# A chunked scan solved through its two diagonal blocks, with unit keys and odd value products placed elsewhere

### What does this kernel compute?

```python
# first block, per head
lam = jnp.exp(jnp.sum(lq[0] * lq[1])) - jnp.exp(jnp.sum(lq[2] * lq[3])) + lam_init
...
prep_c = rwkv_prepare(rw_c, *rw_par)                 # the keys are scaled to unit length in here
S_c, y_c = wkv_bidir(S0, *prep_c[:6])
prep_l = rwkv_prepare(rw_l, *rw_par)
_, y_l = wkv_bidir(S_c, *prep_l[:6])
...
# second block, odd mixer, per block of queries
parts = [jnp.broadcast_to(sink_col, (b, kvh, g, tq, 1)), s_ctx]
...
p = jax.nn.softmax(jnp.concatenate(parts, axis=-1), axis=-1).astype(vc.dtype)
```

### What does the change do?

In the scan, the off-diagonal block is masked from the stack products into `Bo` on the block's own side, 64 partitions wide, in place of `Ao` from the diagonal products. U comes from three products: P X into a bank, its copy by ACT into `MA` (`near`), `Bo` times that into a second bank, its copy by ACT (`far`), and P times that added to the first bank, which is then read as before. The state's product for X is issued between levels 3 and 4. From step 5 on the stacks are issued after the diagonal products and the values' transposes.

Elsewhere, `unit_keys(2)` and `unit_keys(3)` are issued on DVE after the heads of the differential attention are normed, and the squares of the last keys one round earlier. The two exponentials of lambda are taken just ahead of that attention. In the odd mixer two of the four value products are issued after the first pair's scores; the barrier is replaced by a wait for the rotated keys; ACT takes a one-element exponential ahead of the attention; and the sink's term has a semaphore of its own, so that the first exponential of a pair waits for the first maximum only.

```diff
+        diag.append(np.concatenate([after & bd, before & ~bd], 1))
     c["stack"] = np.concatenate(stack, 1).astype(np.float32)
...
-                Ao=region(power + 768, 256, "p (j n) -> p j n", j=4),
+                Bo=region(power + 768, 256, "p (j n) -> p j n", j=4),
...
@@ -1096,9 +1096,6 @@
                         last = nc.tensor.transpose(banks[j[0]][:, jt * P:(jt + 1) * P], key_pair(4 * d + jt, cs[d]), ident)
                     done(j, last)
 
-                if step not in AHEAD:
-                    stacks(step)
-
...
@@ -1116,11 +1113,16 @@
                 values = gave["act"]
 
                 squared, seeded, keyed, mixed = {}, {}, {}, {}
+                across = gave["dve"]
+                if step not in AHEAD:
+                    stacks(step)
                 for level in range(5):
                     for hh in range(2):
                         w = SC[hh]
                         if level == 0:
-                            pe.wait_ge(S("diagonal_in"), 2 * step + hh + 1)
+                            pe.wait_ge(back["dve"], across - 1 + hh)
+                            if step not in AHEAD:
+                                pe.wait_ge(S("stack_in"), 2 * (step - AHEAD.stop) + hh + 1)
                         else:
                             pe.wait_ge(back["act"], squared[hh])
                         if level == 1:
@@ -1146,6 +1148,16 @@
                                     last = mm(b[g, jt, 64:128], mk, ak, True, True)
                             done(j, last)
                             squared[hh] = gave["act"]
+                    if level == 3 and step:
+                        for hh, h in enumerate(HALVES):
+                            pe.wait_ge(S("state_ready"), step)
+                            pe.wait_ge(back["act"], keyed[hh])
+                            j = job("dve")
+                            b = banks[j[0]][:, 0:256].rearrange("p (j n) -> p j n", j=4)
+                            for jt in range(4):
+                                for d in range(2):
+                                    last = mm(b[HALVES[d], jt, :], ar(d, jt, cs[d])[h, 0:64], wkv[h, d, jt, :], True, True)
+                            done(j, last)
                     if level == 0:
                         pe.wait_ge(back["act"], values)
...
-                if step:
-                    for hh, h in enumerate(HALVES):
-                        pe.wait_ge(S("state_ready"), step)
-                        pe.wait_ge(back["act"], keyed[hh])
-                        j = job("dve")
-                        b = banks[j[0]][:, 0:256].rearrange("p (j n) -> p j n", j=4)
-                        for jt in range(4):
-                            for d in range(2):
-                                last = mm(b[HALVES[d], jt, :], ar(d, jt, cs[d])[h, 0:64], wkv[h, d, jt, :], True, True)
-                        done(j, last)
-
+                by_unit = lambda j: banks[j[0]][:, :].rearrange("p (d j n) -> p d j n", d=2, j=4)
+                by_tile = lambda j: banks[j[0]][:, 0:256].rearrange("p (j n) -> p j n", j=4)
+                near, far, solved = {}, {}, {}
                 for hh in range(2):
                     w = SC[hh]
                     pe.wait_ge(back["dve"], seeded[hh])
-                    j = job("act")
-                    b = banks[j[0]][:, :].rearrange("p (j n) -> p j n", j=4)
+                    pe.wait_ge(back["act"], keyed[hh])
+                    near[hh] = job("act")
                     for jt in range(4):
-                        quad(b[:, jt, 0:64], w["Ao"][:, jt, :], w["Pt"][:, jt, :])
-                        last = quad(b[:, jt, 64:128], w["Pt"][:, jt, :], id2)
-                    done(j, last)
+                        last = quad(by_tile(near[hh])[:, jt, :], w["Pt"][:, jt, :], w["X"][:, jt, :], jt == 0, jt == 3)
+                    done(near[hh], last)
                     mixed[hh] = gave["act"]
                 for hh in range(2):
                     w = SC[hh]
                     pe.wait_ge(back["act"], mixed[hh])
-                    j = job("dve")
-                    b = banks[j[0]][:, 0:256].rearrange("p (j n) -> p j n", j=4)
+                    far[hh] = job("act")
                     for jt in range(4):
-                        last = quad(b[:, jt, :], w["MA"][:, jt, 64:128], w["MA"][:, jt, 0:64])
-                    done(j, last)
-                    seeded[hh] = gave["dve"]
-
-                solved = {}
+                        last = quad(by_tile(far[hh])[:, jt, :], w["Bo"][:, jt, :], w["MA"][:, jt, 0:64])
+                    done(far[hh], last)
+                    mixed[hh] = gave["act"]
                 for hh in range(2):
                     w = SC[hh]
-                    pe.wait_ge(back["dve"], seeded[hh])
-                    pe.wait_ge(back["act"], keyed[hh])
-                    j = job("act")
-                    b = banks[j[0]][:, 0:256].rearrange("p (j n) -> p j n", j=4)
+                    pe.wait_ge(back["act"], mixed[hh])
                     for jt in range(4):
-                        last = quad(b[:, jt, :], w["Pt"][:, jt, :], w["X"][:, jt, :])
-                    done(j, last)
+                        for g in HALVES:
+                            last = mm(by_tile(near[hh])[g, jt, :], w["Pt"][g, jt, :], w["MA"][g, jt, 64:128], False, True,
+                                      skip_group_check=True)
+                    done(near[hh], last)
                     solved[hh] = gave["act"]
 
                 each = [(d, jt, hh, h) for d in range(2) for jt in range(4) for hh, h in enumerate(HALVES)]
-                by_unit = lambda j: banks[j[0]][:, :].rearrange("p (d j n) -> p d j n", d=2, j=4)
...
@@ -1528,18 +1526,22 @@
                     turned(x - 2)
             turned(7)
             w = unit(8)
-            st["free"][-1] = st["n"] + 2
+            st["free"][-1] = st["n"] + 4
             j = job("act")
-            for i in range(4):
-                for k in range(KD):
-                    last = mm(banks[j[0]][:, i * P:(i + 1) * P], A[:, k, i * P:(i + 1) * P],
-                              w[:, k * P:(k + 1) * P], k == 0, k == KD - 1)
-                if i == 0:
-                    turned(8)
-            done(j, last)
-            drained()
-            phase(4)
-            attention("swa", swa_pairs())
+
+            def odd_values(lo, hi):
+
+                for i in range(lo, hi):
+                    for k in range(KD):
+                        last = mm(banks[j[0]][:, i * P:(i + 1) * P], A[:, k, i * P:(i + 1) * P],
+                                  w[:, k * P:(k + 1) * P], k == 0, k == KD - 1)
+                return last
+
+            odd_values(0, 1)
+            turned(8)
+            odd_values(1, 2)
+            pe.wait_ge(S("rotated_odd"), 9)
+            attention("swa", swa_pairs(), lambda u: done(j, odd_values(2, 4)) if u == 0 else None)
...
@@ -1616,7 +1618,8 @@
                         it = pairs[u]
                         for x in range(2):
                             act.wait_ge(S("max_" + name), 2 * u + x + 1)
-                            if x == 0 and it["sink"] is not None:
+                            if x == 1 and it["sink"] is not None:
+                                act.wait_ge(S("sink_" + name), u + 1)
                                 f(it["aux"], it["aux"], ACT.Exp)
                             b = a.take()
...
@@ -1653,8 +1656,6 @@
             copies(4, lambda j: q_in[:, j, :])
             copies(4, lambda j: k_in[:, j, :])
             copies(4, lambda i: v_in[:, i, :])
-            act.wait_ge(S("lam_dots"), 1)
-            a.signals(f(small[:, LM + 2:LM + 4], small[:, LM:LM + 2], ACT.Exp), "lam_exp")
             for x in range(8):
                 n = SEQ if x < 4 else T
                 src = q_in[:, x, :] if x < 4 else k_in[:, x - 4, :]
@@ -1686,6 +1687,8 @@
                 b = a.take()
                 a.given(f(gate_at(m, n), b[:, 0:SEQ], ACT.Tanh, scale=0.5))
 
+            act.wait_ge(S("lam_dots"), 1)
+            f(small[:, LM + 2:LM + 4], small[:, LM:LM + 2], ACT.Exp).then_inc(S("lam_exp"), 1)
             attention("diff", diff_pairs(), second_slab)
             second_slab(AT_NORM - 1)
...
@@ -1748,9 +1751,10 @@
                         for hh in range(2):
                             b = a.take()[:, 0:256].rearrange("p (j n) -> p j n", j=4)
                             a.given(f(SC[hh]["X"], b, ACT.Copy))
-                for hh in range(2):
-                    b = a.take()[:, :].rearrange("p (j n) -> p j n", j=4)
-                    a.given(f(SC[hh]["MA"], b, ACT.Copy))
+                for part in range(2):
+                    for hh in range(2):
+                        b = a.take()[:, 0:256].rearrange("p (j n) -> p j n", j=4)
+                        a.given(f(SC[hh]["MA"][:, :, 64 * part:64 * part + 64], b, ACT.Copy))
                 for hh in range(2):
                     b = a.take()[:, 0:256].rearrange("p (j n) -> p j n", j=4)
```

(83 more changed lines are left out.)

### Where does the old version spend its time?

How to read it: one execution, slowest core, us unless ns; L and a number is a source line. 1 busy time by engine, 2 the same in 40 slices (tenths; PEclk the granted TensorE clock), 3 DMA queues, 4 the chain that set the end, 5 groups by cost and what they waited for, 6 DMA issues and landing times.

```text
span 2301.2 us, 39984 instructions
## 1 busy us (share of the span) xinstructions
PE 2182.9 (95%) x16502; PEld 1520.4 (66%) x16502; DVE 1059.6 (46%) x2304; ACT 472.5 (21%) x1056; POOL 0.2 (0%) x4
## 2 busy tenths in 40 slices
PE   6999899999998999999999999989999999899998
PEld 4554446899886334333344577568888887779998
DVE  2046857654514222221223557255444643547786
ACT  3010242344212000000002127211010001341100
POOL 0000000000000000000000000000000000000000
PEclk8999999999998999999999999999999999999999
DMA  9265797200164999999992120122222223113441
GB/s 373 91 240 222 270 403 311 73 4 4 57 257 172 385 422 422 422 422 422 422 418 107 56 92 1 37 73 79 87 92 92 88 96 110 56 56 135 175 168 74
DMA packets 59191, 430.67 MB, mean 187 GB/s; under 512 B 6560, under 2 KB 6816, under 8 KB 7456
## 3 DMA queue, kind: packets, MB, share of 16 engines
q1 hardware_dynamic: 57168, 416.31, 45.8%
q10 hardware_dynamic: 1872, 12.17, 1.4%
HBM read 427.40 MB, written 1.05 MB: 186 GB/s over the span
## 4 chain that ended last, share of the span: by engine, by line
PE 81%; DMA 10%; DVE 5%; ACT 2%; issue 1%; SPq 0%; ACTq 0%; DVEq 0%
PE bank L616 79%; DMA arena<-in_w 8%; DMA ring<-in_w 2%; PE bank L795 1%; DVE bank L2002 1%; ACT arena L1622 0%; DVE normed L1958 0%; DVE arena L2091 0%; PE bank L1096 0%; DMA arena<-in_xin 0%; ACT arena L1628 0%; DVE arena L2218 0%; PE bank L1113 0%; ACT arena L1753 0%; DVE arena L2247 0%
## 5 line engine op out<-in xcount | busy, mean ns | idle before, releaser
L616 PE MATMUL bank<-arena 64*64 64x64 f32 (+9 forms) x8962 | 875.9, 299 | 24.0 <-DMA arena<-in_w 5.5
L616 PEld LDWEIGHTS bank<-arena 64*64 64x64 f32 (+4 forms) x8962 | 631.0, 153 | 238.1 <-issue 185.0
L616 PE MATMUL bank<-normed,ring 128*128 128x256 f32 (+3 forms) x1984 | 512.9, 417 | 11.0 <-DVE normed L1977 5.7
L616 PEld LDWEIGHTS bank<-normed,ring 128*128 128x128 f32 (+1 forms) x1984 | 354.5, 195 | 159.0 <-issue 117.5
L616 PE MATMUL bank<-ring,arena 128*64 128x512 f32 (+1 forms) x1008 | 210.6, 611 | 13.1 <-DMA ring<-in_w 11.6
L616 PE MATMUL bank<-arena,ring 128*128 128x256 f32 (+1 forms) x1136 | 214.8, 339 | 4.1 <-DVE arena L2719 3.6
L616 PEld LDWEIGHTS bank<-arena,ring 128*128 128x128 f32 x1136 | 184.2, 191 | 22.8 <-DVE arena L2719 4.2
L616 PEld LDWEIGHTS bank<-ring,arena 128*64 128x64 f32 (+1 forms) x1008 | 64.2, 133 | 144.5 <-issue 125.5
L2499 DVE TENSOR_TENSOR arena<-arena,bank 128x512 f32<-128x512 f32 x68 | 46.6, 685 | 133.6 <-PE bank L616 131.6
L1864 ACT ACTIVATE arena<-arena 128x256 f32<-128x256 f32 (+1 forms) x88 | 32.0, 363 | 344.2 <-DVE arena L2716 217.7
L616 PE MATMUL bank<-normed,arena 128*128 128x256 f32 (+1 forms) x416 | 79.9, 335 | 0.0
(11 more groups left out here) (392 smaller groups left out, 1746.6 us busy)
## 6 DMA issues: line engine op xcount, KB each, us to landing
ring<-in_w SPq DMA_DIRECT2D x298, 1024.0 KB, 8.1
arena<-in_w SPq DMA_DIRECT2D x99, 1024.0 KB, 16.6
arena<-in_xin ACTq DMA_DIRECT2D x1, 2048.0 KB, 8.6
arena<-in_nab ACTq DMA_DIRECT2D x1, 2048.0 KB, 8.6
con<-in_con ACTq DMA_DIRECT2D x1, 1280.5 KB, 13.5
sw<-in_sw ACTq DMA_DIRECT2D x1, 1280.0 KB, 5.5
sw<-in_sw ACTq DMA_DIRECT2D x1, 1168.0 KB, 19.8
arena<-in_xin ACTq DMA_DIRECT2D x1, 1024.0 KB, 4.8
```

Of the source, the lines that this page charges most:

```text
L616: return nc.tensor.matmul(o, l, r, start=start, stop=stop, **kw)
```

### How fast was the old version?

| what | before |
| --- | --- |
| median time, 3 runs | 2300.26 us |
| profiled execution: its own time / its span | 2302.99 us / 2301.2 us |
| busy share: PE, DVE, ACT | 95%, 46%, 21% |
| stretch of the scan, 421 to 605 us: PE busy, DVE busy, ACT busy | 179.82, 90.34, 79.30 of 184 us |
| share of the DMA engines at 255:260, 265:270, 270:275, 280:290 us | 1.02, 0.57, 0.00, 0.98 |
| PE busy at 2002:2022 us (odd attention) | 18.92 of 20 us |

### What did the forecast say?

All three places were taken to lie on the path that sets the end. Gains of 7.5, 7.8 and 6.5 us sum to 21.8 us, giving 2278.5 us, taken as 2279, range 2270 to 2288.

### Faster or slower?

The edit saved 1.0% of the run time.

The changed kernel takes 2276.03 us, the median of 4 runs (2274.03 to 2278.05), against 2299.53 us before (4 runs, 2298.73 to 2301.16). The ratio is 0.9897, with a 95% interval of 0.9883 to 0.9912: 23.5 us less, 20 to 27 by the interval. The profiled execution took 2274.03 us, with a span of 2272.2 us; its span is 29.0 us under that of before, so the two profiled executions lie further apart than the medians.

A forecast was written before the change was run, and what follows sets the result against it.

The forecast's parts named there:

- gain 7.8 us: Before the first attention: without two deferred key calls on DVE, about 4.5 us each, PE resumes some 8.5 us earlier; gain 7.8 us.
- the stream begins earlier as well: Weight stream, the next limit after the keys' move: idle at 270:275 with the ring full, so it too would start earlier.
- the 9 us of DVE: The two moved key calls, about 4.5 us each, were to fall into DVE's wait for the LoRA products.
- wait of 13.62 us: Weight stream at 302 us: taken as the next limit on PE once the keys are moved, with a 13.62 us wait.
- 1.0 us less in each of 8 steps: Tail of each scan step: narrower products, shorter copies and no sum save 1.0 us a step; scan gain 7.5 us.
- mostly in its slack: Scan: the extra masks for `Bo` cost DVE about 1 us a step, mostly while it has time to spare.
- gain 6.5 us: Odd attention: filled hand-overs at its start save 4 us, earlier exponentials 2 to 3 us over 16 pairs; gain 6.5 us.
- The worst case of the forecast: Whole kernel: the strongest way to end on the other side, about 2306 us; slower had a chance of 0.02.
- its three conditions: Keys' 9 us given back before the scan's preparation; stream hides PE's gain; `Bo` masks put DVE on every step's path.

### Why was the prediction right in the sum and wrong in two of its terms?

The kernel took 2276.03 us against 2299.53 us. The forecast was 2279 us, from three gains: 7.5 us in the scan (the new way to U, through the diagonal blocks), 7.8 us from making two of the unit keys later, 6.5 us in the odd attention. The main cause of the gain is that PE no longer stands still behind DVE and ACT, or works at a slow clock behind such a wait, in four places (lambda, the unit keys, the tail of a scan step, the start and the laps of the odd attention), and nothing behind swallowed it. The largest share is the unit keys': done alone, their move took the kernel from 2299.79 to 2287.43 us (ratio 0.9947, interval 0.9929 to 0.9965).

- **Unit keys, "gain 7.8 us": too small.** The wait that it removes was read rightly: the stretch to the first transposes of the differential attention fell by 8.05 us with this part alone. What the term left out is the clock. Before, PE was idle for 8.28 us, and the granted clock fell to 0.50 of full at 270 to 275 us; the stretch behind, without any change in it, took 41.5 to 42.1 us where PE had been idle and 39.4 us where it had not; the first 28 matmuls and transposes behind it account for the whole of the difference (6.30 us before, 3.72 after). So the idle time cost about 10.5 us, not 8. The Trainium skill, "TensorE: Matmul & The Clock Gate", Part 1, says that the array's clock is gated to half by default and that activity releases it; the trace agrees, with 0.50 behind the idle time and 1.00 throughout 265 to 275 us after. That the stream begins earlier as well came out as forecast. That the 9 us of DVE fit where they were put did so nearly: PE waits 0.68 us for them (1.39 us with this part alone). The "wait of 13.62 us" for weights was a misreading: 13.62 us is how long the transfer took, and PE waited 1.42 us for it and 4.50 us in all between 302 and 331 us.
- **Scan, "1.0 us less in each of 8 steps": the step that failed.** The tail did get 0.90 us shorter in the two steps compared, 4 and 7. But the masks on DVE that cut the off-diagonal block `Bo` out of the stack products, put down as "mostly in its slack", are in slack only in steps 0 to 3 (0.75 to 1.10 us gained in each; 0.58 in step 4). In steps 5 to 7, where the stacks are made late, DVE's masks stand between the stacks and the return of a bank that level 1 of the repeated squaring needs. Step 5 lost 0.18 us, and steps 6 and 7 gained 0.05 and 0.08. With the four late masks left out of each of these steps they were 3.1 us shorter in all, each of them 0.93 to 1.07 us shorter than before the change, and the wait was gone. With the scan's part alone the scan's stretch fell from 188.5 to 184.1 us (ratio of the whole kernel 0.9984, 0.9974 to 0.9994). The gain was about 4.2 us, not 7.5.
- **Odd attention, "gain 6.5 us": right in size**, and near in its parts. The start gained 3.0 us (4 were forecast), and the 16 pairs 3.2 us (2 to 3 forecast; 0.9 us of slow clock in the first eight transposes is a part of it, which the forecast did not have), mainly since the lap moved from DVE, ACT and PE in turn (3.33 us a pair) to DVE alone (3.11). This part alone took the kernel from 2299.79 to 2293.38 us (ratio 0.9976, 0.9963 to 0.9989).
- **Lambda: a term that was missing.** The change also moves the two exponentials of the differential attention's factor lambda, and the forecast gave them nothing. They stood between square roots. ACT loaded a table, waited for the dots, took the exponentials of two elements, and loaded the other table back, 1.28 us each time; PE stood still for 2.33 us and then did 24 products in 4.48 us instead of 2.78. With this part alone the stretch from the last value copy to the second norm reciprocal fell from 18.3 to 14.0 us and the kernel to 2296.21 us (ratio 0.9983, 0.9972 to 0.9994). The Trainium skill, "ScalarE: Activation LUTs", What ACT_TABLE_LOAD costs, gives about 1283 ns for a load and 1380 ns for a drain at every change of set. The loads agree with it; the drain does not show in these rows, as the square root starts at 130.78, 0.01 us behind its load. By the page's full price two switches would be 5.3 us of ACT, an estimate that the rows do not bear out.

That the forecast of the sum came so close was in part luck, two errors of opposite sign: 3.3 us too much in the scan, and 4.3 + 2.6 us too little from lambda and the clock. By stretches the parts give 4.2 + 10.5 + 4.2 + 6.6 = 25.5 us; by the ratios of the four parts alone 3.9 + 12.2 + 3.7 + 5.5 = 25.3 us, each with an interval of 2 to 4 us to either side. The whole change measured 23.5 us (20 to 27). So the parts add up to within what was measured, and no overlap between them is shown. The worst case of the forecast, 2306 us, had no sum behind it, and each of its three conditions failed: PE waited at most 1.39 us for the moved keys and no longer than before for weights, and the masks reached the path in three steps of eight.

What stays open is how the cost in steps 5 to 7 divides between the bank's late return and DVE's whole load. In step 7 0.71 of the 0.97 us end with the last mask, which gives the bank back at 571.60 us, and PE goes on at 571.65; the other 0.26 us lie ahead of level 2, and no run separates the two. Nor was the odd mixer's part divided: its earlier values, the barrier, the table load and the semaphore of its own were only measured together, apart from start and laps.

### What carries over to other kernels?

Where PE waits on one long operation of another engine, look for what in that operation is not needed yet: here two reciprocals of 3.36 us, with their small operations, gave back 8.0 us of waiting and also 2.6 us of slow clock behind it. An operation that is "in slack" in most iterations can be on the path in the iterations with another order, so read one step of each kind before multiplying. An activation of another table between two of the same kind costs two loads: here 2 x 1.28 us of ACT, for exponentials of two elements a partition.

### What did the runs show of the hardware that had not been expected?

- The clock was lower behind a short wait too. Behind 2.33 us in which PE waited, the granted clock of 128 to 132 us was 0.76, and 24 products took 1.7 us longer. Wait and slow clock together cost 4.0 us.
- Stretches that no edit touches differ between executions by more than one part of this change is worth. From ACT's table load at 338.75 us to the scan's first transposes the six profiles of before, after and the four parts show 79.9 to 84.4 us. In the slowest (before) the granted clock behind a wait for weights was 0.76 at 395 to 405 us; in the quickest (the scan's part alone) it was 1.00 at 390 to 400. The ends of two profiled executions are therefore a poor measure of 4 us. Stretches between events near the change are a better one: among the kernels in which a stretch was not changed, the lambda stretch agrees to 0.1 us, the scan's to 0.3, the one behind the first transposes to 0.6, and the odd attention's to 0.9.
